# Block sums of a Strassen MLP made earlier and issued from another engine, and its low parts split anew

**Profile.** How to read it: one execution, slowest core, us unless ns; L and a number is a source line. 1 busy time by engine, 2 the same in 40 slices (tenths; PEclk the granted TensorE clock), 3 DMA queues, 4 the chain that set the end, 5 groups by cost and what they waited for, 6 DMA issues and landing times. The chain is left out here.

```text
span 688.4 us, 14047 instructions
## 1 busy us (share of the span) xinstructions
PE 671.0 (97%) x5515; PEld 645.7 (94%) x5515; DVE 422.7 (61%) x786; ACT 328.8 (48%) x666; POOL 288.4 (42%) x358
## 2 busy tenths in 40 slices
PE   8999999999999999999989799999999999999996
PEld 5999999999998689999989799999999999999995
DVE  7746656576654546589885844656556547564346
ACT  6767566777665334555553423424425334244122
POOL 4556334445455034407831601603406108048417
PEclk9999999999999999999999989999999999999999
DMA  7466554563659924225559838757855244242003
GB/s 234 142 207 210 138 154 122 131 178 91 193 160 328 356 75 153 92 62 171 167 129 299 246 81 221 215 145 203 223 167 175 90 138 153 91 143 75 1 1 130
DMA packets 57432, 108.28 MB, mean 157 GB/s; under 512 B 6165, under 2 KB 21557, under 8 KB 56599
## 3 DMA queue, kind: packets, MB, share of 16 engines
q1 hardware_dynamic: 46022, 90.90, 39.7%
q0 software_dynamic: 4480, 12.59, 10.7%
q10 hardware_dynamic: 6864, 3.90, 1.9%
HBM read 101.76 MB, written 30.77 MB: 193 GB/s over the span
## 5 line engine op out<-in xcount | busy, mean ns | idle before, releaser
L806 POOL TENSOR_TENSOR w_lo<-w_raw,w_hi 128x256 fp32r<-128x256 f32 x144 | 121.8, 887 | 146.2 <-ACT w_hi L935 146.2
L2015 PE MATMUL acc<-h_hi,w_hi 128*128 128x288 f32 (+1 forms) x416 | 128.8, 310 | 0.9 <-DVE h_lo L1411 0.4
L2015 PE MATMUL acc<-h_lo,w_hi 128*128 128x288 f32 (+1 forms) x416 | 119.6, 288 | 0.0
L2015 PE MATMUL acc<-h_hi,w_lo 128*128 128x288 f32 (+1 forms) x416 | 119.6, 287 | 0.0
L1952 DVE TENSOR_TENSOR res<-res,acc 128x256 f32<-128x256 f32 x96 | 37.7, 434 | 75.8 <-PE acc L2414 75.8
L2015 PEld LDWEIGHTS acc<-h_hi,w_hi 128*128 128x128 f32 x416 | 78.6, 189 | 3.0 <-DVE h_lo L1411 1.4
L2414 PE MATMUL acc<-m_hi,w_hi 128*128 128x256 f32 (+1 forms) x384 | 79.9, 290 | 0.0
L2414 PE MATMUL acc<-m_lo,w_hi 128*128 128x256 f32 (+1 forms) x384 | 79.6, 289 | 0.0
L2414 PE MATMUL acc<-m_hi,w_lo 128*128 128x256 f32 (+1 forms) x384 | 79.6, 289 | 0.0
L2015 PEld LDWEIGHTS acc<-h_lo,w_hi 128*128 128x128 f32 x416 | 78.6, 189 | 0.3
L2015 PEld LDWEIGHTS acc<-h_hi,w_lo 128*128 128x128 f32 x416 | 78.2, 188 | 0.0
(11 more groups left out here) (422 smaller groups left out, 1931.3 us busy)
## 6 DMA issues: line engine op xcount, KB each, us to landing
w_raw<-weights SPq DMA_DIRECT2D x42, 512.0 KB, 3.5
block_sums<-weights SPq DMA_DIRECT2D x24, 512.0 KB, 5.2
raw_a<-weights SPq DMA_DIRECT2D x28, 256.0 KB, 3.9
block_sums<-weights POOLq DMA_DIRECT2D x12, 512.0 KB, 7.6
block_sums<-block_sums POOLq DMA_DIRECT2D x12, 512.0 KB, 6.4
raw_b<-weights SPq DMA_DIRECT2D x24, 256.0 KB, 2.9
raw_c<-weights SPq DMA_DIRECT2D x22, 256.0 KB, 3.3
w_raw<-weights SPq DMA_DIRECT2D x18, 256.0 KB, 3.5
```

The costliest lines, as they stand in the source:

```text
L806: op = pool.tensor_tensor(w_lo[:, slot, part], w_raw[:, stage, part], w_hi[:, slot, part].bitcast(F32), ALU.subtract)
L2015: mm = pe.matmul(out, w[:, slot, cols(k)], x[:, ks[k], halves(hf)], start=(fresh and k == 0 and pas == 0), stop=last)
```

**Starting point.**

| | us |
|---|---|
| median of three runs | 690.23 |
| profiled execution, its own time | 690.23 |
| span of its profile | 688.4 |
| TensorE busy | 671.0 (97%) |
| VectorE busy | 422.7 (61%) |
| ScalarE busy | 328.8 (48%) |
| GpSimd busy | 288.4 (42%) |

**Computes.**

```python
z = h @ w_in                       # 1024 -> 22 tiles of 128 columns
o_a = moba_attention(...); o_b = stick_breaking_attention(...); o_c = chunk_spatial_gating(...)
mixed = concatenate([o_a, o_b, o_c])
h = layer_norm(ALPHA * h + mixed @ w_out)
f = square(relu(h @ w_ff1)) @ w_ff2          # 1024 -> 4096 -> 1024
h = layer_norm(ALPHA * h + f)
```

**Change tried.** It does three things. The 24 copies are issued by ScalarE, two ahead of the attention items and two in every three items behind, where before the SyncE queue issued 14 of them beside the weight units and 10 in the rounds. The 24 adding transfers are issued by GpSimd behind the low parts of units 5 to 20, two behind an odd unit and one behind an even one, where before they were spread over the whole kernel up to the rounds. And in the rounds the even parts of an item have their low parts made by VectorE and the odd ones by GpSimd, where before it went by up and down weights.

```diff
-        SUM_UNITS = (5, 7, 9, 11, 13, 15, 17, 19, 21, 23, 31, 33, 35, 37)
-        SUM_ITEMS = range(2, 2 + 4 * ROUNDS - len(SUM_UNITS))
...
         def by_dve(i):
-            return is_up(item_of(i)[0])
+            return item_of(i)[1] % 2 == 0
...
-                sp.dma_start(block_sums[t, j], sum_start(t, j)).then_inc(sum_copied, 16)
...
             def load_unit(u, slot, count):
-                if u in SUM_UNITS:
-                    copy_sum(SUM_UNITS.index(u))
...
                         load_block(it, x)
-                        if x == 3 and it in SUM_ITEMS:
-                            copy_sum(len(SUM_UNITS) + SUM_ITEMS.index(it))
...
             for u in range(4, IN_UNITS + RING):
                 lo_part(u % RING, u % STAGE, u)
-                sum_behind(u)
+                if 5 <= u < 21:
+                    for _ in range(2 if u % 2 else 1):
+                        add_sum(added)
+                        added += 1
...
-                    if x == 1 and it + 1 in SUM_ITEMS:
-                        add_sum(len(SUM_UNITS) + SUM_ITEMS.index(it + 1))
...
+            def copy_sum(n):
+                if n >= 4 * ROUNDS:
+                    return
+                t, j = n // 4, ADD_ORDER[n % 4]
+                if n:
+                    act.wait_ge(sum_copied, 16 * n)
+                act.dma_start(block_sums[t, j], sum_start(t, j)).then_inc(sum_copied, 16)
             read_half(0)
+            copy_sum(0)
             read_half(1)
             stack_q_hi(0, 0)
             stack_k_hi(0)
+            copy_sum(1)
             hi_unit(RING)
...
                     keep_turned(n - 2)
+                if n % 3 != 1:
+                    copy_sum(2 + n // 3 * 2 + (n % 3) // 2)
...
-                            for i in ((0, 1), (2, 3), (4, 5), (6,), (7,))[m - 3]:
-                                part_rest(i)
+                            part_rest((0, 2, 4, 6, 7)[m - 3])
...
+                            if x != 3:
+                                part_rest(PARTS * t + PRODUCTS * p + x + 8)
                             if x == 4:
                                 part_rest(PARTS * t + PRODUCTS * p + x + 7)
-                            if x != 3:
-                                part_rest(PARTS * t + PRODUCTS * p + x + 8)
```

More of the change, by code:

```diff
@@ L852, in add_sum @@
                 pool.dma_start(block_sums[t, j], sum_addend(t, j), accum_op=ALU.add, max_dma_last_dim=8192).then_inc(sum_added, 16)
-            def sum_behind(u):
-                if u - 2 in SUM_UNITS:
-                    add_sum(SUM_UNITS.index(u - 2))
+            added = 0
             for u in range(4, IN_UNITS + RING):
                 lo_part(u % RING, u % STAGE, u)
-                sum_behind(u)
+                if 5 <= u < 21:
+                    for _ in range(2 if u % 2 else 1):
+                        add_sum(added)
+                        added += 1
                 if u in (10, 12):
@@ L893, in segment @@
                     lo_part((FF0 + j) % RING, (FF0 + j) % STAGE, c["unit"] + j)
-                    sum_behind(c["unit"] + j)
             def rounds():
```

**Predicted.** The prediction took TensorE to bound the kernel where the change acts. From 690 us it took off 8 for the rounds and added 10 for GpSimd's chain and 5 for ScalarE's stalls: 697 us, range 681 to 720.

**Outcome.** Change in run time: +3.8%.

The kernel after the change takes 714.46 us (median of four runs, 711.59 to 719.0) against 689.17 us before (median of four, 685.41 to 691.53): a ratio of 1.038, interval 1.030 to 1.046. The profiled execution has a span of 713.3 us (before 688.4).

The account below looks back on a forecast made before the run.

Parts of the forecast that it names:

- TensorE bounds the kernel and the change adds only waits: Attention stage and rounds: TensorE busy nine tenths or more, nearly so in rounds; its work stays, only waits come or go.
- The chain of adding transfers needs about 175 us: GpSimd, units 5 to 20: 24 chained transfers at 7.3 us each need about 175 us, 48 us longer than now.
- That chain costs TensorE 5 to 15 us, near the end of the stage: Late attention stage: part of GpSimd's chain falls behind unit 20, so TensorE waits 5 to 15 us; 10 in the sum.
- the ring's three units of lead: Weight ring, attention stage: TensorE needs a unit's low part some three units (25 us) after it is made.
- ScalarE's waits for the copies bring a few microseconds, 5 in the sum: Softmax path, attention stage: ScalarE stalls about 2 us eleven times; a few microseconds reach TensorE, 5 in the sum.
- The terms add up: Whole kernel: gains and losses are summed, 690 - 8 + 10 + 5 = 697 us.
- The rounds gain about 8 us, since GpSimd's adding transfers leave them: MLP rounds: about 6 us at one TensorE stall beside a transfer, perhaps 2 us of smaller waits elsewhere.
- The even split of the subtractions is worth zero: Rounds: splitting subtractions evenly over VectorE and GpSimd brings zero, since neither was full.
- The strongest way to the other side: the slack hides everything, 682 us: Weight ring's slack hides the whole chain and ScalarE's stalls, rounds lose their stall: 682 us; chance of faster 0.25.

**Why the prediction was right in direction and short in size.**

The change makes the kernel 3.8% slower, 714.46 us against 689.17 us. The forecast was 697 us, between 681 and 720: 10 us lost to GpSimd's chain of adding transfers, 5 lost to ScalarE's waits for its copies, 8 won in the rounds. The direction and the two places of the loss were right; both losses were far larger than priced, and the measured time lies near the upper end of the range.

The main cause is shown: two compute engines wait in their own instruction streams for the transfers (ScalarE for the copy that it issued just before, GpSimd for that copy and for its own last adding transfer), and each of the two waits is enough to slow the attention stage. With ScalarE's wait taken off and GpSimd's left, the kernel took 709.72 us. With GpSimd's taken off and ScalarE's left, on equally dense transfers, it took 711.22 us. With both off and every transfer still in the stage, it took 678.11 us. (In the last two kernels the adding transfers also start two units later, and two of the four sums of a round read a weight block instead of an earlier sum, so they hold other values.) By the point where TensorE reaches its 1,500th matmul, either wait alone costs 34 us, both together 38 us.

**TensorE bounds the kernel and the change adds only waits.** Right. The work on TensorE is the same, and the stage that was full now has gaps.

**The chain of adding transfers needs about 175 us.** The length is right: the chain ran from 43.06 to 215.87 us, 173 us, and the low part of unit 20 (one of the 512 KB pieces of weights) came 45 us late. That it fits so well is partly luck. The forecast took 7.3 us for each of 24 transfers; they landed in 6.6 and 5.8 us, which makes 149 us, and the rest passed between one landing and the next issue.

**That chain costs TensorE 5 to 15 us, near the end of the stage.** This term was mis-sized. Alone (ScalarE's wait removed) it cost 34 us, and not only at the end: TensorE was 10 us behind at its 500th matmul, at 83 us. The forecast took the ring's three units of lead as slack to be used up once, and left out that three other things hang on GpSimd's subtraction: the reload of the raw weights, VectorE, and TensorE's clock. SyncE reloads a raw slot only behind it, so ScalarE then stood 38.7 us in front of raw weights (with its own wait removed, 40 to 220 us), with softmax work queued behind it. VectorE is held up when GpSimd has a backlog, as the timeline of the changed kernel shows (start, us, engine, operation):

```profile
61.41 0.81 POOL L838 DMA_DIRECT2D block_sums<-block_sums  x1 [3.11 <-DMA block_sums<-weights]
...
61.98 3.02 POOL L790 TENSOR_TENSOR w_lo<-w_raw,w_hi 128x256 fp32r<-128x256 f32 x4
...
62.07 3.15 DVE L1490 TENSOR_SCALAR prob<-prob,rinv 128x384 f32<-128x384 f32 x1
```

The scaling of the probabilities, 0.4 us at other places, lasts 3.15 us, until the run of four subtractions is through, and TensorE's two longest waits for that line hold 6.3 us. It goes with GpSimd's wait: with ScalarE's removed and GpSimd's kept, nine VectorE instructions of the stage that usually take under 0.9 us ran 2.5 to 4.0 us beside four subtractions each; with GpSimd's removed and ScalarE's kept, none did.

And the clock: once TensorE had gaps, the granted clock of 50 to 200 us was 0.91 on average, with stretches at 1.2 GHz instead of 2.4, worth 13.5 us. In the run with no waits it was 1.00. The windows with one wait each, GpSimd's alone and then ScalarE's alone, split the 34 us into 22 and 23 us of idle time and some 12 and 10 us of clock:

```profile
50.00:200.00 150.00, 128.23 (x1012) 122.90 (x1011) 94.01 (x175) 79.93 (x191) 63.09 (x90) 0.92 0.86 217
```

```profile
50.00:200.00 150.00, 126.55 (x1001) 120.94 (x1000) 72.79 (x180) 79.36 (x192) 66.06 (x89) 0.93 0.81 211
```

The forecast priced idle time alone.

**ScalarE's waits for the copies bring a few microseconds, 5 in the sum.** Mis-sized as well: 34 us when they stood alone among dense transfers, 19 us with the adding transfers spread out. ScalarE's own stall was not far from the estimate of 2 us eleven times: 27.1 us where it stood alone among dense transfers, 20.7 us with the adding transfers spread out (50 to 200 us). What failed is the share that reaches TensorE. The forecast took a quarter; among dense transfers TensorE stood idle for 23 us beside ScalarE's 27.1 us, and lost 10 us of clock on top. In the changed kernel ScalarE's stall was 39.2 us: copies landed in 6.0 us where 5.1 had been taken, and some steps cost far more than 2 us, as at 91 us:

```profile
86.64 0.27 ACT L1078 ACTIVATE prob_t<-acc 128x128 f32<-128x128 f32 x1
91.18 0.55 ACTq L1030 DMA_DIRECT2D block_sums<-weights  x1
91.78 0.60 ACT L1100 ACTIVATE m_hi<-o_bank 128x512 fp32r<-128x512 f32 x1 [4.87 <-DMA block_sums<-weights]
```

ScalarE has the next copy as its next instruction and gets to no other work for 4.87 us, while the read of `o_bank`, which needs no transfer, stands behind it.

**The terms add up.** This step failed too. The prediction summed 10 and 5; the two waits overlap, so they cost 34, 34 and together 38 us. For the same reason, taking off either one gives back only 4 to 5 us. The critical chain, with its 86 us under the name that the copies share with half of the adding transfers, is no evidence on what removing a wait brings: with ScalarE's waits gone the ratio to before went from 1.038 to 1.034, within the noise.

**The rounds gain about 8 us, since GpSimd's adding transfers leave them.** The gain was 13.5 us (491.8 to 478.3 us between matmuls 1,500 and 5,500): 6.8 us at the place that the forecast had priced at 6, another 3 us in the next two rounds, and 3 us just ahead of the rounds that the forecast had not seen. But the adding transfers did not have to leave the rounds for it. With them put back there, the copies early and the new split of the low parts kept, the gain stayed (478.9 us); with ScalarE's wait removed as well, TensorE ran level with the kernel before up to its 3,200th matmul and gained 9.8 us in the rounds. The trace of before shows what stood there. GpSimd waited for SyncE's copies in front of its adding transfers (82.3 us in all from 300 to 640 us), its subtractions piled up, and the backlog ran as one unbroken run beside which VectorE stood still. GpSimd first, then VectorE:

```profile
381.80 0.79 POOL L852 DMA_DIRECT2D block_sums<-block_sums  x1 [1.38 <-DMA block_sums<-weights]
382.36 3.06 POOL L905 TENSOR_TENSOR w_lo<-raw_a,w_hi 128x256 fp32r<-128x256 f32 x4
385.16 5.75 POOL L905 TENSOR_TENSOR w_lo<-raw_c,w_hi 128x256 fp32r<-128x256 f32 x8
...
432.22 0.80 POOL L852 DMA_DIRECT2D block_sums<-block_sums  x1
432.78 3.06 POOL L905 TENSOR_TENSOR w_lo<-raw_b,w_hi 128x256 fp32r<-128x256 f32 x4
```

```profile
432.78 3.62 DVE L1905 TENSOR_TENSOR more_lo<-raw_c,more_hi 128x512 fp32r<-128x512 f32 x1
...
479.30 3.89 DVE L1905 TENSOR_TENSOR more_lo<-w_raw,more_hi 128x512 fp32r<-128x512 f32 x1
```

A subtraction that VectorE began at 382.92 us took 8.59 us and ended at 391.5, when GpSimd's run of twelve had ended at 390.9, and those at 432.78 and 479.30 us take 3.62 and 3.89 us instead of about 1. TensorE had its three idle gaps of the rounds right behind them, 3.8, 1.2 and 1.5 us, the first as a wait for VectorE:

```profile
PE o_bank L2443 <- DVE hid L1936: 3.8, 1, 3.8
```

Behind that first gap its clock was at 1.2 GHz for 6.8 us, half of which is lost. In the profiles after the change no such instruction is left in the rounds. That the gain comes from here is read from the traces. That the new split isn't needed for it is shown: with the old split and all transfers early, matmuls 1,500 to 5,500 took the same time (477.8 us). But whether the early copies alone, or the new split alone, would bring it with the adding transfers left in the rounds stays open; neither was tried by itself.

**The even split of the subtractions is worth zero.** Right for the changed kernel, by that same run with the old split.

**The strongest way to the other side: the slack hides everything, 682 us.** It did not happen in the changed kernel, but its time is near what the kernels without the waits show, 678 us. The gain of the rounds was there; the two waits buried it.

The Trainium skill bears on both findings. "DMA: Bandwidth & Descriptors", in its rules for kernel authors, says to issue a DMA early, compute, and wait on its semaphore late. The runs agree: with GpSimd free and the same dense transfers, ScalarE waiting for the copy four places earlier instead of the one just before turned 711.22 into 678.11 us. "SBUF — State Buffer", in its section on the two separate sides, says that GpSimd and VectorE share a port pair that is an exclusive lock, taken for the whole of one instruction, and that a VectorE instruction with two inputs in SBUF needs it beside a GpSimd one that reads SBUF. It also says that DMA and compute engines don't contend. The trace agrees that VectorE stands still beside GpSimd, but longer than for one instruction: a subtraction with two inputs took 8.59 us, through a run of twelve of GpSimd's. It agrees on the DMA: TensorE was full (149.03 of 150 us) at a DMA share of 0.96.

**What to carry to other kernels.**

An engine that computes should not have its own transfer as the thing that it waits for next: let the wait trail by several transfers (more counters), or space the transfers so that each has landed before the next is due. A kernel with the adding transfers spaced and the copies' wait trailing took 678.69 us, 1.2% less than before the change. When two engines wait like this side by side, undoing one shows almost nothing, so try both before calling the traffic the cause. A full DMA share by itself says little while every load still has lead, but the same traffic makes a wait longer where an engine stands in front of a transfer.

**What the runs showed of the hardware.**

- VectorE can stand still through several GpSimd instructions in a row, not only one: the `m_lo` subtraction of the kernel before, usually about 0.7 us a piece, began at 382.92 us and took 8.59 us, until twelve GpSimd subtractions that followed a transfer's issue without a gap had run at 0.7 to 0.8 us each. Where the GpSimd run began behind a gap (376.69 us in the kernel before), the two engines shared: four GpSimd subtractions took 3.73 us instead of 3.06, two of VectorE's `more_lo` 2.03 us instead of about 1.4 (a single one beside no GpSimd work took 0.68 us).
- DRAM-to-DRAM copies and adding transfers at a DMA share of 0.96 over 150 us cost TensorE under 2 us (matmul 1,500 at 189.2 against 187.5 us) where no engine waited for them, though their own landing times grew to 7.1 and 9.5 us.
- Gaps of a few microseconds on TensorE, repeated from 50 to 200 us of the changed kernel, went with a mean granted clock of 0.91 there: a loss of 13.5 us on top of 25 us of idle time.
